# A hybrid decoder layer on one core: another order in attention, transposed expert matmuls, first rows ahead of most weights, key splitting inside compress

## The diff under test

- make_constants loads only chunk 0 of w_proj; project loads the first rows and the gains, and then chunks 1 and on. The zero columns are stored at the end of project, from the zeros in vwin, in three DMAs.
- split_keys is gone; compress does its work, ScalarE ahead of the hidden activations, VectorE behind the key rows. keyA and keyB are allocated ahead of compress.
- In attend the filler has another order, a set of maxima ("fin") must stand ahead of the scores two jobs later and its transpose ("Xm") one job ahead, and TensorE no longer waits for GpSimd's zeroing at the start.
- In experts gate and up are computed as FF x rows: the weights are the stationary operand, 128 columns of them at a time, and xT is the moving one. The product is hT itself, so the four transposes of h and the copy of them are gone.

```diff
                          (K.vc[:, :, :], 0.0), (K.kcT[0:HD, :, NC:P], 0.0),
@@ -168,15 +166,14 @@
         @block.sync
         def _(sp):
 
-            w_view = K.w_in[0].rearrange("(k p) n -> p k n", p=P)
-            for n, (o, m) in enumerate(CHUNKS):
-                sp.dma_start(K.w_proj[:, :, o:o + m], w_view[:, :, o:o + m]).then_inc(K.s_w[n], 16)
-
-            sp.wait_ge(s_zero, 1)
-            zt = K.zT_d.rearrange("(c p) t -> p c t", p=P)
-            sp.dma_start(zt[:, :, 0:HALO], zrow[:, :, 0:HALO]).then_inc(s_pad, 16)
-            sp.dma_start(zt[:, :, HALO + SEQ:ZT_COLS], zrow[:, :, :]).then_inc(s_pad, 16)
-            sp.wait_ge(s_pad, 32)
+            load_projection(sp, K, 0)
+
+
+def load_projection(eng, K, n):
+
+    o, m = CHUNKS[n]
+    eng.dma_start(K.w_proj[:, :, o:o + m],
+                  K.w_in[0].rearrange("(k p) n -> p k n", p=P)[:, :, o:o + m]).then_inc(K.s_w[n], 16)
 
 
...
         block = ctx.enter_context(nc.Block())
@@ -262,6 +259,8 @@
             sp.dma_start(gain[:, :], K.attn_norm_g[0].partition_broadcast(P)).then_inc(s_gain, 16)
             for n, g in enumerate((K.q_norm_g[0], K.k_norm_g[0, 1], K.k_norm_g[0, 2])):
                 sp.dma_start(gqk1[:, n, :], g.partition_broadcast(P)).then_inc(s_gain, 16)
+            for n in range(1, len(CHUNKS)):
+                load_projection(sp, K, n)
 
...
                 if not (isinstance(j, int) and j == NT - 1):
@@ -278,6 +277,12 @@
             sp.sem_inc(s_zst, 16)
             tiles(sp, Chain(sp, c_none[0]), step)
             store_z(NT - 1)
+            zeros = K.vwin[:, 0:NCH, :, 0:HD]
+            sp.dma_start(zT_view[:, :, 0:HALO], zeros[:, :, 0, 0:HALO]).then_inc(s_pad, 16)
+            for g in range(NKV):
+                o = HALO + SEQ + g * HD
+                sp.dma_start(zT_view[:, :, o:o + HD], zeros[:, :, g, :]).then_inc(s_pad, 16)
+            sp.wait_ge(s_pad, 48)
             sp.wait_ge(s_zst, 16 * NT + 16)
             sp.wait_ge(s_hst, 16 * NT)
...
         @block.sync
@@ -541,6 +547,13 @@
                     posT = T[0:HD, a * CMP_BLOCK + half:(a + 1) * CMP_BLOCK]
                     nc.scalar.copy(kv2[half * HD:half * HD + HD, a, :, SEQ:SEQ + n],
                                    posT.unsqueeze(1).to_broadcast([HD, NKV, n])).then_inc(s_kv[a], 1)
+            act.wait_ge(s_rows, 1)
+            act.wait_ge(s_blocks, 1)
+            for g in range(NKV):
+                nc.scalar.copy(K.keyB[:, g, :], K.kselT[:, g, :]).then_inc(s_high, 1)
+            act.wait_ge(s_high, 2)
+            for g in range(NKV):
+                nc.scalar.copy(K.keyA[0:HD, g, :], K.keyB[0:HD, g, :].bitcast(F32)).then_inc(s_split, 1)
...
                 nc.scalar.copy(bias[:, a:a + 1], H[2 * a][:, NC + 1:NC + 2]).then_inc(s_bs, 1)
@@ -570,9 +583,14 @@
             key_rows(win[:, :, 0:WINDOW], sel[:, :, 0:WINDOW], 0.0, 3).then_inc(s_row0, 1)
             key_rows(win[:, :, WINDOW:], sel, pick[HD:96, 0:1], 1)
             dve.wait_ge(s_row0, 1)
-            key_rows(sel, sel, pick[HD:96, 0:1], 1)
+            key_rows(sel, sel, pick[HD:96, 0:1], 1).then_inc(s_rows, 1)
             dve.wait_ge(s_pos, 2)
             key_rows(K.kcT[HD:96, :, :], K.kcT[HD:96, :, :], pick[HD:96, 0:1], 2)
+            nc.vector.memset(K.zero_row[:, :], 0.0)
+            for g in range(NKV):
+                dve.wait_ge(s_high, g + 1)
+                nc.vector.tensor_tensor(K.keyA[HD:P, g, :], K.kselT[0:HD, g, :],
+                                        K.keyB[0:HD, g, :].bitcast(F32), ALU.subtract).then_inc(s_split, 1)
             dve.wait_ge(s_sq, 1)
             nc.vector.tensor_reduce(ss[0:NC, :], sq[0:NC, :, :], AX, ALU.add).then_inc(s_ss, 1)
...
             dve.wait_ge(s_rr, 1)
@@ -593,6 +611,7 @@
                 c.mark(ins)
                 c.sync()
             make_masks(nc, K, put, pick, s_pos)
...
             pool.wait_ge(s_p, 1)
@@ -606,31 +625,6 @@
         o = OFF_MERGE + b * D + half * (D // 2)
         eng.dma_start(K.wm[half][:, :, ts(b, D // 2)],
                       K.w_in[0].rearrange("(k p) n -> p k n", p=P)[:, :, o:o + D // 2]).then_inc(K.s_wm, 16)
-
-
-def split_keys(nc, K):
-
-
-    with ExitStack() as ctx:
-        S = Sems(nc, ctx, "s")
...
@@ -677,8 +671,11 @@
     whole = sum(map(share, filler))
     out, n, done = [], 0, 0
     for k, x in enumerate(body):
-        if x[0] == "S" and x == score_jobs(*x[1:4])[0]:
-            need = ("Xm",) + x[1:4]
+        for ahead, kind in ((1, "Xm"), (2, "fin")):
+            soon = [y for y in body[k:] if y[0] == "S"][ahead:ahead + 1]
+            if x[0] != "S" or not soon or soon[0] != score_jobs(*soon[0][1:4])[0]:
+                continue
+            need = (kind,) + soon[0][1:4]
             while need in filler[n:]:
                 out.append(filler[n])
                 done += share(filler[n])
...
@@ -697,32 +694,32 @@
         return [("Q", t, 0), ("low", t, 0), ("Q", t, 1), ("low", t, 1), ("C", t, 0), ("C", t, 1)]
 
     def probs(t):
-        return [("norm", t, 0), ("norm", t, 1), ("Xc", t, 0), ("Xc", t, 1), ("cv", t)]
+        return [("Xc", t, 0), ("Xc", t, 1), ("cv", t)]
+
+    def norms(t):
+        return [("norm", t, 0), ("norm", t, 1)]
 
     def largest(t, br, g):
         return max_jobs(t, br, g) + [("fin", t, br, g)]
 
     def window(t):
-        return ([("Xb", t)] + largest(t, 0, 0) + largest(t, 0, 1) + [("Xm", t, 0, 0), ("Xm", t, 0, 1)])
-    seq = first(0) + probs(0) + [("blocks", 0)] + window(0)
+        a, b = largest(t, 0, 0), largest(t, 0, 1)
+        return [("Xb", t)] + a + b[:1] + [("Xm", t, 0, 0)] + b[1:] + [("Xm", t, 0, 1)]
+    seq = first(0) + norms(0) + probs(0) + [("blocks", 0)] + window(0)
     for t in range(NT):
         more = t + 1 < NT
         body = []
         for br in range(2):
             for g in range(NKV):
                 body += score_jobs(t, br, g) + [("last", t, br, g)]
-        filler = []
-        rows = largest(t, 1, 0)
+        a, b = largest(t, 1, 0), max_jobs(t, 1, 1)
         if more:
-            filler += rows[:2] + first(t + 1) + rows[2:] + probs(t + 1)
+            q, c = first(t + 1)[:4], first(t + 1)[4:]
+            filler = a[:2] + q[:2] + a[2:4] + q[2:] + a[4:] + c[:1] + b[:1] + [("Xm", t, 1, 0)] + c[1:]
+            filler += b[1:4] + norms(t + 1) + b[4:] + probs(t + 1) + [("fin", t, 1, 1), ("blocks", t + 1)]
+            filler += [("Xm", t, 1, 1)] + window(t + 1)
         else:
-            filler += rows
-        filler += [("Xm", t, 1, 0)] + largest(t, 1, 1)
-        if more:
-            filler += [("blocks", t + 1)]
-        filler += [("Xm", t, 1, 1)]
-        if more:
-            filler += window(t + 1)
+            filler = a + b[:2] + [("Xm", t, 1, 0)] + b[2:] + [("fin", t, 1, 1), ("Xm", t, 1, 1)]
         seq += spread(body, filler)
...
@@ -993,7 +991,6 @@
                                         start=st == every[0], stop=st == every[-1])
                 last.then_inc(s_pv, 1)
 
-            pe.wait_ge(s_z, 4)
             for st in order:
...
                     values(st[1:])
@@ -1019,8 +1016,8 @@
                     filled(act, st)
                 if kind == "Q":
                     g = st[2]
-                    if t == 0 and g == 0:
-                        act.wait_ge(s_z, 4)
+                    if t < 2 and g == 0:
+                        act.wait_ge(s_z, 2 * t + 2)
                     if t:
...
                         act.wait_ge(s_qa, 6 * t + 3 * g - 3)
@@ -1705,16 +1702,15 @@
         wg, wu, wd = K.wg, K.wu, K.wd
         xg, xT = sb("x_gathered", [P, D]), sb("xT", [P, KD, P])
         cur = sb("idx_now", [P, 1], U32)
-        sg, h, hT, y = sb("silu", [P, FF]), sb("h_rows", [P, FF]), sb("hT", [P, KF, P]), sb("y_rows", [P, D])
-        G, U = ps("G", [P, FF]), ps("U", [P, FF])
+        sg, hT, y = sb("siluT", [P, KF, P]), sb("hT", [P, KF, P]), sb("y_rows", [P, D])
+        G, U = ps("GT", [P, KF, P]), ps("UT", [P, KF, P])
         T = [ps(f"T{i}", [P, 4, P]) for i in range(2)]
-        TH = ps("TH", [P, KF, P])
         Y = [ps(f"Y{i}", [P, 512]) for i in range(2)]
         S = Sems(nc, ctx, "e")
         s_gu, s_wd = K.s_gu, K.s_wd
         s_ix, s_xg, s_tx, s_xT = S("idx"), S("gathered"), S("xT_psum"), S("xT")
         s_g, s_u, s_sg, s_h = S("gate_psum"), S("up_psum"), S("silu"), S("h")
-        s_th, s_hT, s_dn, s_ye, s_ys = S("hT_psum"), S("hT"), S("down_psum"), S("y_rows"), S("y_stored")
...
         y_view = K.y_d.rearrange("(b p) n -> b p n", p=P)
@@ -1770,22 +1766,20 @@
                         pe.wait_ge(s_gu[par], ep * 32 + 32)
                         pe.wait_ge(s_xT, g * 2 + 2)
                         pe.wait_ge(s_h, g + 1)
-                        for k in range(KD):
-                            last = nc.tensor.matmul(G[:, :], xT[:, k, :], wg[par][:, k, :],
-                                                    start=(k == 0), stop=(k == KD - 1))
+                        for f in range(KF):
+                            for k in range(KD):
```

(39 more changed lines are left out.)

## What the kernel has to compute

```python
# SEQ 2048, D_MODEL 1024, 8 heads of 64 in 2 KV groups, 32 experts with FF 512, top-1 group then top-2 experts
h = rmsnorm(x, attn_norm_g); z = h @ w_in                       # 1024 x 4376: q, six k/v groups, gates, conv, merge
kc = rmsnorm(compress(kv[:, :, 0], ...)); vc = compress(kv[:, :, 1], ...)   # gelu(blk @ w1) @ w2
attn = nsa(q, kc, vc, k_sel, v_sel, k_win, v_win, nsa_gates, slopes)  # compressed + 8 selected blocks + window 512
mg = sigmoid(z[..., OFF_MERGE:] + merge_b)
x = x + (mg[..., :D_MODEL] * (attn @ w_attn_out) + mg[..., D_MODEL:] * conformer_conv(...)) @ w_out
# hier_moe: tokens sorted by expert, padded to blocks of 128 rows
def expert_block(args):
    tok, w, e = args
    xb = hp[tok]
    y = (jax.nn.silu(xb @ w_g[e]) * (xb @ w_u[e])) @ w_d[e]
    return y * w[:, None]
x = x + hier_moe(rmsnorm(x, ffn_norm_g), ...)
x = x + sigmoid(rmsnorm(x, ple_norm_g) @ w_ple_gate + b_ple_gate) * (p @ w_ple_proj)
```

## Where the time went without the edit

| | |
|---|---|
| time of the kernel, median of 3 (lowest to highest) | 4264.14 us (4258.54 to 4264.44) |
| time of the profiled execution | 4267.13 us |
| its span in the trace | 4265.5 us |
| TensorE matmul (PE) busy | 3868.2 us, 91% |
| TensorE weight load (PEld) busy | 1961.5 us, 46% |
| VectorE (DVE) busy | 1665.7 us, 39% |
| ScalarE (ACT) busy | 951.4 us, 22% |
| GpSimd (POOL) busy | 420.5 us, 10% |
| granted TensorE clock, mean | 0.954 of full |
| expert gate, up and down matmuls (L1774, L1778, L1792) | 331.9, 330.4 and 333.9 us, 752 passes each |
| blocks of 128 rows that the experts run | 47 |

### Its profile

The page is one execution under the profiler, slowest core; times in us unless marked ns, Lnnn a source line. Parts: engine busy times, 40 slices in busy tenths (PEclk is TensorE's granted clock), DMA queues, the critical chain, the costliest instruction groups (busy, mean ns, idle before and its releaser), DMA issues. The chain is left out here.

```text
span 4265.5 us, 37623 instructions
## 1 busy us (share of the span) xinstructions
PE 3868.2 (91%) x12197; PEld 1961.5 (46%) x12199; DVE 1665.7 (39%) x4259; ACT 951.4 (22%) x1831; POOL 420.5 (10%) x594
## 2 busy tenths in 40 slices
PE   6999978999999986499999999949999999998999
PEld 3555545555555553244444444434444444443444
DVE  1111125454555553877667767540000000000344
ACT  1211123443444442001101111101111111111232
POOL 1111132111121210000000000000000000000211
PEclk9999987998999998799999999969999999999999
DMA  3111115000000002211111111148635557666332
GB/s 136 49 52 44 40 41 202 6 11 6 6 11 11 11 8 106 71 34 42 50 36 43 48 46 34 41 153 328 253 135 219 185 201 280 226 220 229 106 124 93
DMA packets 171688, 419.77 MB, mean 98 GB/s; under 512 B 11701, under 2 KB 32185, under 8 KB 171608
## 3 DMA queue, kind: packets, MB, share of 16 engines
q1 hardware_dynamic: 138608, 309.87, 20.5%
q10 hardware_dynamic: 20200, 62.61, 3.8%
q0 software_dynamic: 12800, 46.27, 3.1%
HBM read 330.71 MB, written 88.01 MB: 98 GB/s over the span
## 5 line engine op out<-in xcount | busy, mean ns | idle before, releaser
L1446 DVE SCALAR_TENSOR_TENSOR d_conv_acc<-d_conv_in,d_conv_tapsT,d_conv_acc 128x128 f32<-128x128 f32 x2040 | 541.0, 345 | 0.0
L459 PE MATMUL a_Z<-w_proj,a_hT 128*128 128x512 f32 (+1 forms) x1280 | 506.8, 557 | 0.7 <-ACT a_hT L336 0.7
L1349 PE MATMUL d_G<-w_merge,d_hT 128*128 128x512 f32 x1024 | 448.9, 597 | 5.4 <-DMA d_hT<-hT_d 5.4
L1792 PE MATMUL e_Y<-w_down,e_hT 128*128 128x512 f32 x752 | 333.9, 597 | 33.9 <-issue 33.9
L459 PEld LDWEIGHTS a_Z<-w_proj,a_hT 128*128 128x128 f32 x1280 | 243.2, 191 | 253.5 <-issue 238.6
L1774 PE MATMUL e_G<-w_gate,e_xT 128*128 128x512 f32 x752 | 331.9, 594 | 0.9 <-DVE e_xT L1823 0.9
L1778 PE MATMUL e_U<-w_up,e_xT 128*128 128x512 f32 x752 | 330.4, 592 | 0.0
L1055 ACT ACTIVATE b_pT_ring<-b_X 128x512 f32<-128x512 f32 x412 | 244.7, 598 | 325.3 <-PE b_X L977 242.8
L1349 PEld LDWEIGHTS d_G<-w_merge,d_hT 128*128 128x128 f32 x1024 | 194.0, 192 | 237.9 <-issue 237.9
L992 PE MATMUL b_O<-b_pT_ring,vsel 128*65 128x512 f32 x544 | 278.9, 607 | 1.4 <-ACT b_pT_ring L1055 1.4
L1827 DVE TENSOR_TENSOR e_h_rows<-e_U,e_silu 128x512 f32<-128x512 f32 x47 | 32.5, 692 | 618.8 <-PE e_U L1778 618.8
(11 more groups left out here) (348 smaller groups left out, 4531.3 us busy)
## 6 DMA issues: line engine op xcount, KB each, us to landing
w_gate<-in_w_exp_gate SPq DMA_DIRECT2D x32, 2048.0 KB, 10.6
w_up<-in_w_exp_up SPq DMA_DIRECT2D x32, 2048.0 KB, 15.6
w_down<-in_w_exp_down SPq DMA_DIRECT2D x32, 2048.0 KB, 21.1
y_d<-e_y_rows ACTq DMA_DIRECT2D x47, 512.0 KB, 8.3
y_d<-zero_row SPq DMA_DIRECT2D x1, 16384.0 KB, 53.5
w_proj<-in_w_in SPq DMA_DIRECT2D x4, 2048.0 KB, 14.9
a_x_rows<-in_x SPq DMA_DIRECT2D x16, 512.0 KB
hT_d<-a_hT SPq DMA_DIRECT2D x16, 512.0 KB, 2.6
```

Of the source, the lines that this page charges most:

```text
L459: last = nc.tensor.matmul(Z[n][:, 0:m], hT[:, k, :], w[:, k, o:o + m], start=(k == 0), stop=(k == KD - 1))
L1349: last = nc.tensor.matmul(G[b][:, :], hT[:, k, :], K.wm[half][:, k, ts(b, HALF)], start=(k == 0), stop=(k == KD - 1))
L1446: ins = nc.vector.scalar_tensor_tensor(acc[:, k, :], src, cwT[:, k, t:t + 1], acc[:, k, :], ALU.mult, ALU.add)
L1792: last = nc.tensor.matmul(Y[b][:, :], hT[:, k, :], wd[par][:, k, ts(b, 512)], start=(k == 0), stop=(k == KF - 1))
```

## Measured

Faster: a run takes 2.5% less time than it did.

The changed kernel takes 4157.7 us (4154.85 to 4159.36, 4 runs) against 4264.23 us (4258.54 to 4264.44) before: a ratio of 0.9753, with a 95% interval of 0.9736 to 0.977, or 106.5 us less. The profiled execution took 4157.15 us, and the mean granted clock is 0.964 (0.954 before).

A forecast was written before the change was run, and what follows sets the result against it. TensorE, busy for 91% of the span, was taken to set the time through its idle time and matmul rate. Terms: 4264 - 25 + 9 - 12 - 60 - 12 = 4164 us, with a range of 4125 to 4215 us.

The forecast's parts named there:

- the experts: Expert blocks: the transposed form removes 1.38 us per block, gate and up cost about the same; 47 blocks save about 60 us.
- attention's order: Attention: the new order moves transposes behind more work, TensorE idles little there; 12 us less.
- Start: Kernel start: with one weight chunk ahead of the first rows, first transposes move from 39.60 to near 15 us; 25 us less.
- Halo stores: Projection's end: the stores return where the next block waits; 4.73 us issue before, two more stores and a landing; 9 us more.
- Splitting the keys into a rounded part and the rest, and the wait for the zeroing: Compress and attention's start: casts beside hidden matmuls, about 8 us less; no wait for four memsets, 4 us less.
- gate and up cost about the same: Experts: four times as many passes, 128 columns with new weights; loads allow 0.11 us, a quarter 512-column pass also 0.11 us.
- TensorE idles little there: Attention: little TensorE idle time to win where the order moves transposes behind more work, so only 12 us.
- The way to a slower kernel: Experts: 128 gate and up passes at compress's 0.22 us take 28.4 us, not 13.8; about 4850 us; slower given 0.11.

## Afterwards

### Why the prediction was right, and where its terms were not

The forecast was 4164 us in a range of 4125 to 4215 us, and the kernel took 4157.7 us, 106.5 us less than before. The total was near by luck: two wrong terms cancelled, the experts with 24 us too much and attention's order with 26 us too little.

The gain has three main parts of about the same size. Putting back attention's old job order took the changed kernel from 4157.7 to 4185.0 us (27 us; 32 us by the ratios to the kernel before). Putting back the old experts on top took it to 4222.0 us (37 us). What was left stood 38 us under the kernel before on the same chip: 29 us of it is an earlier start of attention, from the earlier first rows, the halo stores and the key splitting, which were read from the traces and not undone one by one; attention itself was 8 us shorter too in that trace, with the old order.

- **Start, forecast 25 us less: right.** TensorE's first transposes went from 39.60 to 15.45 us, 24.2 us, and the first row tile's matmuls followed without a gap, so the later weight chunks arrived in time.
- **Halo stores (zero columns beside the convolution's rows) at the projection's end, forecast 9 us more: sign right, size too large.** TensorE's gap between the last transpose of project and the first of compress grew from 10.3 to 14.4 us, by 4.1 us. The step that failed was taking the issue time of the old store, 4.73 us, as its own cost; it had been issued right behind 9.5 MB of weights, and at the new place all three stores were issued in 1.65 us. The rest of the 4.1 us is their landing, 5.6 us after the issue.
- **Splitting the keys into a rounded part and the rest, and the wait for the zeroing, forecast 12 us less: right in mechanism, 9.6 us.** The two rounds of casts of 3.70 us each now end before TensorE's hidden matmuls do. Attention's first transposes no longer wait for the memsets, but they wait 4.1 us for the load of q instead.
- **Experts, forecast 60 us less: right in sign, mis-sized; 36.3 us in the trace, 37 us in the experiment.** The 1.38 us per block between the transposes of x and the down matmuls is gone, as forecast. The step that failed was that gate and up cost about the same when the weights are the stationary operand. They cost about 7.15 us each and not 6.87, so a block gained 0.79 us (23.07 to 22.28 us), 47 times. A pass takes 0.112 us where a quarter of a 512-column pass is 0.107 us, and with only 64 of the 128 columns streamed a pass still took 0.111 us: its columns do not set it, and the weight loads are busy for as long as the matmuls, 346 us for gate. A figure rounded to 0.11 us could not decide a term that is multiplied by 128 passes and 47 blocks, where 5 ns are 30 us.
- **Attention's order, forecast 12 us less: right in sign, far too small, and for the wrong reason.** The step that failed was "TensorE idles little there", which counted idle time only. The stage gained 37.8 us. TensorE's idle time in it barely moved (86.1 to 83.8 us); its busy time for the same 4136 instructions fell by 34.6 us, while the mean granted clock rose from 0.93 to 0.97. With only the old order put back, idle time was 3.5 us longer than in the changed kernel and busy time 21.7 us, at a clock of 0.94. In the old order a stall of 2.61 us ahead of the transposes of the probabilities is followed by 10 us at a clock of 0.53. Such stalls, of 2.5 to 3.3 us, stand in six early tiles. With two of them brought back, of 1.8 and 2.0 us, by scaling the probabilities late again, the tiles they fell in took 5 us more each. The changed kernel's early tiles run at 1.00. The Trainium skill, page "TensorE: Matmul & The Clock Gate", section "What's actually happening", names two states of the array's clock, 1.2 and 2.4 GHz, set by how busy TensorE has just been; the trace agrees, with 0.53 in the 10 us behind the stall and 0.96 and 1.00 later.
- **What in the order does it: the look-ahead rule, not the new list.** With the new rule and the old list the kernel took 4157.7 us, the time of the whole change; with the new list and the old rule it took 4182.3 us. Scaling the probabilities late again in the new list cost only 6 to 10 us. Which half of the rule does it was not tried. Of the stage's 37.8 us, 6 to 13 us were there with the old order too: idle time was that of the kernel before, busy time 12.9 us shorter, at a clock of 0.94 instead of 0.93; why the clock was better behind the same stalls was not found.
- **The way to a slower kernel did not come.** It was that passes of about 128 columns with new weights run as slowly as in compress, 0.22 us each, which gave 4850 us. In the experts they took 0.112 us. That strided reads make the passes of compress slow is still only argued; no run separates it. The clock does not: in the changed kernel 15 of these passes took 3.40 us at a granted clock of 0.50, and 97 took 21.0 us at 1.00, 0.22 us each both times.
- **Not in the forecast:** merge, route and combine were 6.2 us shorter in the trace together; no run was made for them.

### What to carry to other kernels

Price a short stall of a busy TensorE by its own length and by the clock behind it: here, between the old order and the new one in the same kernel, idle time differed by 3 us and busy time by 22; with the look-ahead rule alone it was 14 and 11 us, for the same total. Idle time alone would have told the first case wrong. In a list that all engines follow, place the producer of a matmul's operand one or two jobs ahead by rule, before tuning the rest of the sequence: here the rule was worth the whole 25 us or more and the retuned list nothing. When the weights become the stationary operand, a transpose between two matmuls disappears, but in float32 each pass then costs 0.11 us with its load of 128 columns, so 128 moving columns are about break-even (0.112 us against 0.107 us for a quarter of a 512-column pass) and 64 saved nothing.

### What the runs showed of the hardware that was not expected

With 64 moving columns a float32 pass took as long as with 128 (0.111 and 0.112 us). At the lower clock it nearly doubled: the first expert block of the kernel with 64 columns, which starts behind a wait, needed 13.71 us for its 64 gate passes to the start of the next, 0.214 us each, and the granted clock was 0.50 from 2777 to 2806 us; the down projection began at 2806.41 us. In the changed kernel, with 128 columns, the first gate took 9.83 us for the same 64 passes, and the granted clock was 0.72 from 2776 to 2786 us and 1.00 from there to 2793 us: it came back during them. TensorE's timeline of the first block with half of the rows:

```profile
2777.34 13.91 PE L1771 MATMUL e_GT<-e_xT,w_gate 128*128 128x64 f32 x64 [0.86 <-DVE e_xT L1815]
```

The issue of a DMA on SyncE took longer right behind large loads: the store of the 30 zero columns took 4.73 us to issue behind the weights in the kernel before and 0.51 us at the projection's end in the changed one, where the second load of rows took 4.70 us behind the weights (its timeline at 18.75 us). What holds the queue there was not separated by a run.
